# Wide adaLN units, odd low halves on GpSimd, and an up unit interleaved with its gate unit

**Profile.** The page is one execution under the profiler, slowest core; times in us unless marked ns, Lnnn a source line. Parts: engine busy times, 40 slices in busy tenths (PEclk is TensorE's granted clock), DMA queues, the critical chain, the costliest instruction groups (busy, mean ns, idle before and its releaser), DMA issues.

```text
span 1206.7 us, 20351 instructions
## 1 busy us (share of the span) xinstructions
PE 1146.5 (95%) x7426; PEld 694.5 (58%) x7426; DVE 882.4 (73%) x1376; ACT 591.5 (49%) x1084; POOL 113.1 (9%) x118
## 2 busy tenths in 40 slices
PE   4999999999997999999999999999899998999996
PEld 2545555555544458544444444487555586888885
DVE  4796978879688777778787889647566668655554
ACT  5685575747766424533332322227355454554542
POOL 0003123050601003000000000002000000000000
PEclk8999999999996999999999999999999998999998
DMA  9424240322314243355646456422311214555562
GB/s 386 153 100 140 71 140 35 107 89 78 145 62 183 105 180 135 137 212 189 228 163 230 162 193 240 161 72 76 135 70 70 71 36 140 209 207 191 188 205 80
DMA packets 24535, 174.07 MB, mean 144 GB/s; under 512 B 2720, under 2 KB 2720, under 8 KB 5536
## 3 DMA queue, kind: packets, MB, share of 16 engines
q1 hardware_dynamic: 18432, 128.24, 29.3%
q0 software_dynamic: 4608, 33.56, 7.8%
q10 hardware_dynamic: 1440, 11.53, 2.6%
HBM read 172.27 MB, written 1.05 MB: 144 GB/s over the span
## 4 chain that ended last, share of the span: by engine, by line
PE 84%; DVE 9%; ACT 3%; issue 2%; DMA 1%; SPq 0%; DVEq 0%; ACTq 0%
PE bank L1801 22%; PE bank L1802 22%; PE bank L1803 22%; PE bank L1977 2%; PE bank L2007 2%; PE bank L2018 1%; DVE hl L1065 1%; PE bank L2280 1%; PE bank L1992 1%; PE bank L2294 1%; DVE arena L1460 1%; DVE wl L996 1%; DMA arena<-wada 1%; DVE arena L1463 1%; PE bank L1832 1%
## 5 line engine op out<-in xcount | busy, mean ns | idle before, releaser
L1801 PE MATMUL bank<-hh,wh 128*128 128x512 f16 (+1 forms) x1136 | 384.7, 339 | 6.7 <-DVE hl L1085 2.2
L1802 PE MATMUL bank<-hl,wh 128*128 128x512 f16 (+1 forms) x1136 | 384.1, 338 | 0.0
L1803 PE MATMUL bank<-hh,wl 128*128 128x512 f16 (+1 forms) x1136 | 384.1, 338 | 0.0
L996 DVE SCALAR_TENSOR_TENSOR wl<-raw,wh 128x1024 f16<-128x1024 f32 x220 | 264.8, 1215 | 155.9 <-ACT wh L433 151.6
L433 ACT ACTIVATE wh<-raw 128x1024 f16<-128x1024 f32 x220 | 226.1, 1044 | 260.9 <-PE bank L1803 214.8
L1801 PE MATMUL bank<-arena,wh 128*128 128x256 f16 (+1 forms) x620 | 194.3, 313 | 7.0 <-DVE arena L1516 2.5
L1802 PE MATMUL bank<-arena,wh 128*128 128x256 f16 (+1 forms) x620 | 194.3, 313 | 0.0
L1803 PE MATMUL bank<-arena,wl 128*128 128x256 f16 (+1 forms) x620 | 194.2, 313 | 0.0
L1801 PEld LDWEIGHTS bank<-hh,wh 128*128 128x128 f16 x1136 | 111.8, 98 | 103.4 <-issue 27.2
L1803 PEld LDWEIGHTS bank<-hh,wl 128*128 128x128 f16 x1136 | 111.6, 98 | 86.9
L1802 PEld LDWEIGHTS bank<-hl,wh 128*128 128x128 f16 x1136 | 111.7, 98 | 81.7 <-issue 9.9
(11 more groups left out here) (281 smaller groups left out, 1397.8 us busy)
## 6 DMA issues: line engine op xcount, KB each, us to landing
raw<-wgu SPq DMA_DIRECT2D x44, 1024.0 KB, 4.8
arena<-wadaT POOLq DMA_DIRECT2D x32, 1024.0 KB, 5.0
raw<-wdn SPq DMA_DIRECT2D x16, 896.0 KB, 4.7
raw<-wxg SPq DMA_DIRECT2D x12, 1024.0 KB, 4.9
arena<-wada SPq DMA_DIRECT2D x8, 1024.0 KB, 19.2
raw<-wz SPq DMA_DIRECT2D x8, 1024.0 KB, 4.7
araw<-wada ACTq DMA_DIRECT2D x8, 1024.0 KB, 4.8
raw<-wout SPq DMA_DIRECT2D x8, 1024.0 KB, 5.6
```

Of the source, the lines that this page charges most:

```text
L996: ve.scalar_tensor_tensor(wl[:, u.slot, a:b], raw[:, u.slot, a:b], WS, wh[:, u.slot, a:b], ALU.mult, ALU.subtract).then_inc(lo_done, 1)
L1801: pe.matmul(o, wh[:, u.slot, wsl], ahi[:, k, a:e], start=st, stop=False)
L1802: pe.matmul(o, wh[:, u.slot, wsl], alo[:, k, a:e], start=False, stop=False)
L1803: i = pe.matmul(o, wl[:, u.slot, wsl], ahi[:, k, a:e], start=False, stop=en)
```

**Timings so far.**

| what | value |
|---|---|
| median time of three runs | 1205.1 us |
| the profiled execution's own time | 1209.0 us |
| its span in the trace | 1206.7 us |
| TensorE busy (share of the span) | 1146.5 us (95%) |
| VectorE busy | 882.4 us (73%) |
| ScalarE busy | 591.5 us (49%) |
| GpSimd busy | 113.1 us (9%) |
| chain of waits, TensorE's share | 84% |
| mean granted TensorE clock | 0.979 |

**Computes.**

```python
for i in range(DEPTH):
    sh1, sc1, g1, sh2, sc2, g2 = jnp.split(s_lat @ w_ada[i] + b_ada[i], 6, axis=-1)    # adaLN, also for ctx
    a_lat = modulate(rmsnorm(x_lat, norm1_w[i]), sh1, sc1)
    if i % N_MIXERS == 0:
        m_lat, m_ctx = ssd_mixer(...)      # ends: rmsnorm(y * silu(z), gnorm_w) @ w_out
    else:
        m_lat, m_ctx = diff_attn(...)      # ends: o @ w_o
    x_lat = x_lat + g1 * m_lat
    f_lat = swiglu(modulate(rmsnorm(x_lat, norm2_w[i]), sh2, sc2), ffn_w_gate[i], ffn_w_up[i], ffn_w_down[i])
    x_lat = x_lat + g2 * f_lat
    ...                                    # the same for the context in layer 0
return rmsnorm(x_lat, final_norm_w)
```

**Modification.** The adaLN units that TensorE takes hold 512 columns and half of the rows, where they held 256 columns and all rows: a unit takes four matmuls of 512 columns in place of eight of 256, and two units add into one bank, which is read out once. In the norm gate the scaled chunks go through four buffers in place of two, and GpSimd subtracts the odd chunks' low halves. Behind the attention VectorE forms the norm's inverse before it converts the gate unit's second half; GpSimd converts both halves of the first up unit; and the first gate and up units take H's chunks interleaved, as in layer 0.

```diff
             def ada0_out(p):
+                act.wait_ge(a0_part, p + 1)
+                act.activation(apart4[:, p, :], GB[2 + p % 2][:, :], ACT.Copy).then_inc(a0_out, 1)
...
-                act.activation(gh[:, k, :], nt[:, k % 2, :], ACT.Copy).then_inc(gn_h, 1)
+                act.activation(gh[:, k, :], n4[k % 4], ACT.Copy).then_inc(gn_h, 1)
...
             root(N4, D, 2)
-            cvt_half(Unit(U_GU1 + 1), 0, 0, UF // 2)
             h_hi(N4, TC)
-            cvt_half(Unit(U_GU1 + 1), 1, UF // 2, UF)
+            act.wait_ge(hi_done, Unit(U_GU1 + 1).half + 2)
             ffn(1, U_GU1, U_DN1, TC, False)
...
             for k in range(17):
                 if k < 16:
-                    if k >= 2:
-                        ve.wait_ge(gn_ok, k - 1)
-                    ve.scalar_tensor_tensor(nt[:, k % 2, :], G[:, k, :], gw[:, k:k + 1], OB[1][:, :], ALU.mult, ALU.mult).then_inc(gn_t, 1)
-                if k:
+                    if k >= 4:
+                        ve.wait_ge(gn_ok if k % 2 == 0 else gn_odd, (k - 4) // 2 + 1)
+                    ve.scalar_tensor_tensor(n4[k % 4], G[:, k, :], gw[:, k:k + 1], OB[1][:, :], ALU.mult, ALU.mult).then_inc(gn_t, 1)
+                if k % 2:
                     ve.wait_ge(gn_h, k)
-                    ve.tensor_tensor(gl[:, k - 1, :], nt[:, (k - 1) % 2, :], gh[:, k - 1, :], ALU.subtract).then_inc(gn_ok, 1)
+                    ve.tensor_tensor(gl[:, k - 1, :], n4[(k - 1) % 4], gh[:, k - 1, :], ALU.subtract).then_inc(gn_ok, 1)
...
+            inverse(N4, 2)
             cvt_half(Unit(U_GU1), 1, UF // 2, UF)
-            inverse(N4, 2)
             h_lo(N4, TC)
-            cvt_half(Unit(U_GU1 + 1), 0, 0, UF // 2)
-            cvt_half(Unit(U_GU1 + 1), 1, UF // 2, UF)
+            ve.wait_ge(lo_done, Unit(U_GU1 + 1).half + (LO + 2))
             ffn(1, U_GU1, U_DN1, TC, False)
...
+            for k in range(1, 16, 2):
+                po.wait_ge(gn_h, k + 1)
+                po.tensor_tensor(gl[:, k, :], n4[k % 4], gh[:, k, :], ALU.subtract).then_inc(gn_odd, 1)
             ada_loads(0, ADA_OUT // 2)
...
+            cvt_half(Unit(U_GU1 + 1), 0, 5)
+            cvt_half(Unit(U_GU1 + 1), 1, 6)
...
-                for n in range(2):
-                    for q in range(4):
-                        k = 4 * n + q
-                        i = pe.matmul(AB[32 * q:32 * q + 2, b * UN:(b + 1) * UN], s2[:, k, :], araw[:, k * UN:(k + 1) * UN],
-                                      start=(n == 0), stop=(n == 1))
+                for q in range(4):
+                    i = pe.matmul(AB[32 * q:32 * q + 2, :], s2[:, 4 * b + q, :], araw[:, q * 512:(q + 1) * 512],
+                                  start=(b == 0), stop=(b == 1))
...
+                for q in range(4):
+                    i = pe.matmul(GB[2 + p % 2][32 * q:32 * q + 32, :], s2w[:, 4 * h + q, :], afirst[:, j, q * 512:(q + 1) * 512],
+                                  start=(h == 0), stop=(h == 1))
+                if h == 1:
+                    i.then_inc(a0_part, 1)
...
-                with pe.Fori(0 if layer else 1, FC // 2) as i:
+                for n in range(KC + BEHIND):
+                    for s, k in ((0, n), (1, n - BEHIND)):
+                        if not 0 <= k < KC:
+                            continue
+                        if s == 0:
+                            pe.wait_ge(h_ok, h0 + (0 if layer else KC) + k + 1)
+                        if layer and k % 4 == 0:
+                            pe.wait_ge(lo_done, Unit(ugu + s).half + (LO + 1 + k // 4))
...
+                with pe.Fori(1, FC // 2) as i:
```

More of the change, by code:

```diff
@@ L171, in build @@
         s2w = carve(KC * 32).rearrange("p (k b) -> p k b", k=KC)
-        apart4 = araw[:, :].rearrange("p (u f) -> p u f", u=ADA_FIRST)
+        apart4 = araw[:, :].rearrange("p (u f) -> p u f", u=ADA_FIRST // 2)
         at[0] = mark
@@ L315, in build @@
         g_ok, gl_ok, gz_ok, gsq = sem("g_ok"), sem("gl_ok"), sem("gz_ok"), sem("gsq")
-        gn_t, gn_h, gn_ok = sem("gn_t"), sem("gn_h"), sem("gn_ok")
+        gn_t, gn_h, gn_ok, gn_odd = sem("gn_t"), sem("gn_h"), sem("gn_ok"), sem("gn_odd")
+        n4 = (nt[:, 0, :], nt[:, 1, :], n32[:, 0, :], n32[:, 1, :])
         sg_ok, a32_ok, ah_ok, al_ok = sem("sg_ok"), sem("a32_ok"), sem("ah_ok"), sem("al_ok")
@@ L375, in _ @@
             sp.dma_start(kp[:, :], keep).then_inc(in_kp, 16)
-            load_first(4)
             load_first(0)
+            load_first(1)
             load(Unit(U_SSD0), wxg[0, :, 0:2048])
             sp.dma_start(dtraw, wdt).then_inc(in_dt, 16)
-            for n in range(1, 4):
-                load_first(4 + n)
+            for n in range(2, ADA_FIRST):
                 load_first(n)
@@ L688, in _, with ada0_out @@
                 act.activation(sq[:, k % 2, :], x[:, k, :], ACT.Square).then_inc(sqd, 1)
[L690 to L695, removed]
+            def ada0_out(p):
+                act.wait_ge(a0_part, p + 1)
+                act.activation(apart4[:, p, :], GB[2 + p % 2][:, :], ACT.Copy).then_inc(a0_out, 1)
             root(0, D, 0)
@@ L703, in _ @@
             cvt_half(Unit(U_SSD0), 0, 0, UF // 2)
-            ada0_out(1)
+            ada0_out(0)
             cvt_half(Unit(U_SSD0), 1, UF // 2, UF)
@@ L724, in _ @@
                 if k % 2 == 1 and k < KC - 1:
-                    ada0_out(k + 1)
-                    ada0_out(k + 2)
+                    ada0_out(k // 2 + 1)
             cvt(Unit(U_SSD0 + 1))
@@ L1691, in _ @@
             po.memset(pads, 0.0).then_inc(pads_ok, 1)
-            po.wait_ge(a0_part, ADA_FIRST)
+            po.wait_ge(a0_part, ADA_FIRST // 2)
             po.memset(pre[:, 0], 0.0).then_inc(pads_ok, 1)
@@ L1782, in _, with gemm @@
             cvt_half(Unit(U_V + 1), 0, 4)
+            cvt_half(Unit(U_GU1 + 1), 0, 5)
+            cvt_half(Unit(U_GU1 + 1), 1, 6)
         @block.tensor
         def _(pe):
-            def gemm(u, outs, acts, ks, first, last, width=UN, hooks=None, t0=0, t1=T, ready=None, also=(), early=None, quiet=False, j0=0, inc=1, second=None):
+            def gemm(u, outs, acts, ks, first, last, width=UN, hooks=None, t0=0, t1=T, ready=None, also=(), early=None, quiet=False, j0=0, inc=1, second=None, by_turn=None):
                 ahi, alo = acts
@@ L1794, in gemm @@
                         pe.wait_ge(ready[0], ready[1] + j + 1)
+                    if by_turn is not None:
+                        pe.wait_ge(by_turn[k % 2], k // 2 + 1)
                     for m, o, a, e in [(m, o, t0, t1) for m, o in outs] + list(also):
@@ L1846, in ada0 @@
             def ada0(j):
[L1848 to L1857, removed]
+                p, h = j // 2, j % 2
+                pe.wait_ge(in_ada[j], 16)
+                if p >= 2 and h == 0:
+                    pe.wait_ge(a0_out, p - 1)
+                for q in range(4):
[3 more added lines that the diff above has]
+                    i.then_inc(a0_part, 1)
             def ada0_turn(p):
@@ L1862, in ada0_turn @@
                     pe.wait_ge(mod_ok, p - 1)
[L1863 to L1867, removed]
+                pe.wait_ge(a0_out, p + 1)
+                for c in range(4):
+                    i = pe.matmul((YB, AB)[p % 2][:, 2 * c:2 * c + 2], apart4[:, p, c * P:(c + 1) * P], sum4, start=True, stop=True)
                 i.then_inc(a0_mm, 1)
@@ L1908, in _ @@
             i.then_inc(dt_mm, 1)
-            pe.wait_ge(a0_out, ADA_FIRST)
+            pe.wait_ge(a0_out, ADA_FIRST // 2)
             gemm(u.plus(1), [(0, GB[2][:, :]), (1, GB[3][:, :])], H, range(KC), 0, KC - 1)
@@ L2132, in _ @@
                 for hf in range(2):
-                    gemm(Unit(U_OUT + 2 * n + hf), banks, (gh, gl), range(8 * hf, 8 * hf + 8), 0, 15, ready=(gn_ok, 8 * hf))
+                    gemm(Unit(U_OUT + 2 * n + hf), banks, (gh, gl), range(8 * hf, 8 * hf + 8), 0, 15, by_turn=(gn_ok, gn_odd) if n == 0 else None)
             def half_sum(n, squares, h):
@@ L2154, in ffn @@
                 n0 = layer * FC
+                pe.wait_ge(sg_ok, n0 + 2)
+                pe.wait_ge(a32_ok, n0 + 2)
                 if layer == 0:
-                    pe.wait_ge(sg_ok, n0 + 2)
-                    pe.wait_ge(a32_ok, n0 + 2)
                     for s in range(2):
@@ L2161, in ffn @@
                              hooks={1: lambda: half_sum(N2[1], SQ_X[2] + 6, 1), 4: lambda: half_bcast(N2[1], 1)} if s else None)
[L2162 to L2175, removed]
-                with pe.Fori(0 if layer else 1, FC // 2) as i:
+                for n in range(KC + BEHIND):
[6 more added lines that the diff above has]
+                            pe.wait_ge(lo_done, Unit(ugu + s).half + (LO + 1 + k // 4))
+                        slot = (ugu + s) % 2
+                        for m in range(2):
+                            wsl, o = slice(k * UN + m * P, k * UN + (m + 1) * P), GB[2 * s + m][:, TC:T]
+                            pe.matmul(o, wh[:, slot, wsl], hh[:, k, TC:T], start=(k == 0), stop=False)
```

(11 more changed lines are left out.)

**Forecast.** TensorE, busy 95% of the span, was taken to bound the kernel; 0.7 (end of the attention) + 0.7 (norm gate) + 0.8 + 0.2 (adaLN) = 2.4 us, from 1205.1 to 1202.7 us, range 1200.5 to 1204.9.

**After the run.** Change in run time: +0.23%.

The change makes the kernel slower: 1208.07 us in the median (1205.91 to 1212.30, 22 runs) against 1205.99 us of before in the same comparison (22 runs, one of which took 5432.79 us). The ratio, which is the comparison's own estimate and not the quotient of the two medians, is 1.0023, with a 95% interval of 1.0015 to 1.0031, or 1.8 to 3.7 us lost. The forecast was 1202.7 us.

A forecast was written before the change was run, and what follows sets the result against it.

The forecast's parts named there:

- The end of the attention: After the attention's last residual, where TensorE waits for the norm: inverse first, interleaved units and GpSimd's conversion together save about 0.7 us.
- Moving the inverse ahead of the conversion: Norm behind the attention: the reciprocal no longer waits behind VectorE's gate unit conversion, taking about 0.55 us out of the chain.
- should be in time: GpSimd's up unit conversion: even at twice 2.17 us a half, both halves done 9 us after the raw unit, before use.
- the tail: GpSimd slows VectorE in gate and H, wide adaLN output delays the start: 3 us lost, 0.5 kept, 1207.6 us; slower 0.10.
- Interleaving the two units: First gate and up units on H: fills no wait at the low clock, only removes 0.28 us before the up unit.
- The norm gate: VectorE's eight fewer subtractions shorten nothing inside the stage; next weights come earlier, so the idle at 409.86 goes, some 0.7 us.
- The adaLN units: Same columns in half as many matmuls: about 0.1 us back per unit, 0.8 us for eight in the groups, 0.2 at start.

**Why the prediction was wrong.**

The kernel was forecast at 1202.7 us, 2.4 us faster; it came out 2.1 us slower in the medians, a ratio of 1.0023. The main cause is GpSimd's conversion of the first up unit, which runs while VectorE forms H behind the attention. VectorE's tensor_scalar, 413 ns before, takes 854 ns on average there, and 2.05 and 1.77 us in the two worst cases, as it waits for the GpSimd operation that is under way. The stage from the norm's first sum to the last matmul of the first gate and up units grew from 18.97 to 22.32 us. Put into the kernel before by itself, the conversion made it slower by a ratio of 1.0026 (1.0013 to 1.0038). With the whole change, but VectorE's intermediate tiles in PSUM, the stage took 18.16 us and the kernel had a ratio of 0.9985 (0.9972 to 0.9999). So the conversion brings the loss by itself, and the loss goes when GpSimd does the same work and only VectorE's tiles lie elsewhere.

The end of the attention, forecast to bring 0.7 us (its two terms, 0.55 and 0.28 us, make 0.83), lost 3.35 us:

- Moving the inverse ahead of the conversion was to take 0.55 us out of the chain. With the inverse moved, the new gate and the wide adaLN units, but the up unit converted and multiplied as before, the stage took 18.44 us, 0.53 us less than before, and all of it lies ahead of the first matmul on H. Right.
- GpSimd's conversion "should be in time", argued from its own durations: both halves done about 9 us after the raw unit is there, before they are used. They were in time: GpSimd ended 10.4 us after it began (1008.50 to 1018.94), and TensorE didn't wait for the up unit. This is the step that failed all the same. It asked when GpSimd's result is needed, and not what GpSimd's operations do to the engine on the critical path. The collision stood in the forecast only as the tail, priced at 3 us against the other gains, to 1207.6 us. In H that is what happened, in the gate it isn't, and 10% was too little for a collision that the trace of before already showed.
- Interleaving the two units was to bring only the 0.28 us back, as TensorE meets H at its low clock and has no wait to fill. That holds in the trace of before, where 27 of the 95 steps between the stage's matmuls are at the low level, but not where the low level ends sooner. With the up unit converted and multiplied as before (14 low steps), TensorE waited several times, for H's chunks and for the up unit, and took 13.44 us from the first matmul on H to the last; interleaved, with H's tiles in PSUM (15 low steps), it waited nowhere and took 11.97 us. The two runs differ in H's tiles too, and there is one trace of each, so that the order brought these 1.5 us is likely and not shown. It doesn't show in the whole stage (18.16 against 18.44 us), as GpSimd slowed the steps ahead of H there, and TensorE started 1.19 us later.

The trace of before had shown the collision, in layer 0's feed-forward, where GpSimd already converts parts of units beside VectorE's `hl`. The timeline of before there:

```profile
465.29 2.18 POOL L1775 TENSOR_TENSOR wl<-raw,wh 128x1024 f16<-128x1024 f32 x1
465.75 2.00 DVE L1065 TENSOR_TENSOR hl<-arena,hh 128x256 f16<-128x256 f32 x1
...
469.91 2.17 POOL L1775 TENSOR_TENSOR wl<-raw,wh 128x1024 f16<-128x1024 f32 x1
470.37 1.99 DVE L1065 TENSOR_TENSOR hl<-arena,hh 128x256 f16<-128x256 f32 x1
```

A VectorE subtraction that takes 0.41 us once GpSimd is done there took 2.00 and 1.99 us when it met GpSimd's subtraction. Reading one such neighbour would have put the collision into the sum in place of the tail.

The norm gate, forecast at 0.7 us: right. TensorE's first matmul there waits 2.40 us as before, behind the first low half. The wait before the third w_out unit is gone, and that matmul comes 0.69 us further ahead than the one before it, with 0.1 us more at the second unit. GpSimd takes 1.16 us for each odd low half, and VectorE isn't held up: what it runs meanwhile multiplies by the broadcast, which lies in PSUM (two chunks in 1.40 us, one in 0.75 us before). Its own subtractions, with both inputs in SBUF, fall between GpSimd's: one runs from 379.04 to 379.73 us, GpSimd's neighbours end at 378.85 and start at 379.74.

The adaLN units, forecast at 0.8 us in the groups and 0.2 us at the start: this term was mis-sized, and is nothing. A unit takes 1.04 us with 8 records of 512 columns, as with 16 of 256. From the first such unit to the gate's broadcast it takes 273.42 to 273.46 us in the three traces with wide units, and 273.45 and 273.49 us in the two without. At the start there is rather a loss: from the first norm's sums to the first adaLN unit of the groups it takes 84.85 to 84.91 us in the three traces with wide units, and 84.41 us in the trace of the kernel before with GpSimd's conversion alone. In that one TensorE is at its high level from 19.6 us (the second matmul of the first norm's broadcast takes 0.62 us, 1.06 us in the other three), in the other three only from 25 us or later; whether the wide units cause that was not separated.

The account: 3.35 us lost at the end of the attention and about 0.45 us at the start, less 0.8 us gained behind the gate, make 3.0 us, inside the measured 1.8 to 3.7 us. The gate's own stretch also differs by about 0.6 us between the two traces, through the moment at which TensorE's clock rises (20.5 us of the low level before, 17.1 us after). The run that kept the gate of before, with GpSimd's conversion alone, had 17.1 us as well, and the one with the changed gate and H's tiles in PSUM 20.5 us; so that isn't put down to the change.

**What to carry to other kernels.**

Before work goes to an idle GpSimd, ask what VectorE does in the same microseconds, operation by operation: here those whose tensor inputs all lie in SBUF waited for the GpSimd operation under way, at worst for the whole of it (0.41 us became 2.05 us), and those that took one input from PSUM went on. On a chain that TensorE waits for, give GpSimd short operations, or none, or let VectorE's intermediate tiles lie in a PSUM bank that is idle there. The price of such a collision can stand in the trace already, as it did here, where the same two engines meet elsewhere in the kernel; and fewer, longer matmuls of the same columns are worth a measured unit before they are counted as a gain. That a wait isn't there at TensorE's low clock doesn't say that it isn't there once the clock rises sooner.

**What the runs showed of the hardware.**

A VectorE operation of 0.41 us lasted 2.05 us when it started 0.22 us after a GpSimd subtraction of 2.12 us, and 1.77 us when it started 0.76 us after one of 2.37 us: it ends with GpSimd's operation (0.15 and 0.16 us behind it), and isn't just slower. It was met by tensor_scalar with its tensor input in SBUF (0.41 to 2.05 us), tensor_tensor (0.41 to 2.00 us) and scalar_tensor_tensor (1.22 to 2.05 us) with both inputs in SBUF; a tensor_tensor with one input in PSUM kept its 0.41 us. GpSimd waits in turn where VectorE is first: its first operation took 1.98 us in place of 1.04 us in the run with the conversion alone, where VectorE's conversion of the gate unit had begun 0.16 us earlier.

The Trainium skill, "SBUF — State Buffer", section "Who interferes with whom", states the rule: VectorE's second pair of SBUF ports is GpSimd's, an exclusive lock for a whole instruction; a VectorE instruction takes it in a 2-port mode, or with two SBUF inputs against a GpSimd instruction that reads SBUF, and the one that comes second blocks. The traces agree, with 2.05 us against 0.41 us, and with 0.55 us once the tile lies in PSUM. That the tensor_scalar, with one tensor input, ran in a 2-port mode is shown by no run here.

The fp32 matmuls of four column groups cost by their columns: 16 records of 256 columns and 8 of 512 columns both took 1.04 us.

TensorE's granted clock over the 19 us from the norm's first sum was 0.64 in the two runs where GpSimd held up H, 0.73 before, and 0.82 in the two runs where H ran undisturbed and the inverse came first. TensorE had stood idle for the norm ahead of its first matmul on H, and rose to the high level while it ran them. From one f16 matmul of 256 columns to the next it took 0.21 us at the low level and 0.11 us at the high one.
